# Past attention probabilities turned by VectorE and two DRAM transfers in place of TensorE transposes

## The diff under test

The scores of a group are stored with their columns in another order, (r j k) in place of (j r k): j is the page, r one of four runs of 32 keys in it, k the key in the run. The block mean is now read from PSUM ahead of the scaling. After the exponential VectorE transposes the 128x1024 array in 32x32 blocks in place. SyncE then stores the whole array to a DRAM tensor by one transfer (512 KB) and reads it back by four (128 KB each, each to 32 partitions), so that keys lie on partitions; both stand in SyncE's order of weight loads. The value quads read the result per sequence. Only the 128x128 block of the new tokens still goes through TensorE. ScalarE (before it overwrites the scores with memory scores) and VectorE (before own-pair products) wait for the transfers too.

```diff
 bank uses: pTa0, pTb0, pTa1, pTb1 removed
@@ TensorE
-            mm = pe.matmul(bk(name)[32 * e:32 * e + 32, :], probs[:, 32 * e:32 * e + 32], page[b][e][:],
+            mm = pe.matmul(bk(name)[32 * e:32 * e + 32, :], probs[:, e, :], page[b][e][:],
...
-            pe.wait_ge(s_exp, 2 * L + 1)
-            probs_T(L, 0, "a", 0)
-            probs_T(L, 0, "b", 1)
             w_in_half(21)
-            probs_T(L, 0, "n", 2)
+            probs_T(L, 0)
...
-                    for part in "ab":
-                        drained(f"pT{part}{G}.{L}")
-                value_quad(L, Q_V + n, PT[:, j, :], f"oG{G}.{L}", j == 0, j == 7)
+                    pe.wait_ge(past_moved, 64 * (2 * L + G + 1))
+                value_quad(L, Q_V + n, PT_by_seq[:, :, j, :], f"oG{G}.{L}", j == 0, j == 7)
...
                 if n == 20:
-                    pe.wait_ge(s_exp, 2 * L + 2)
-                    probs_T(L, 1, "a", 0)
-                    probs_T(L, 1, "b", 1)
-                    probs_T(L, 1, "n", 2)
+                    probs_T(L, 1)
@@ ScalarE
-            past_probs(L, 0, "a")
-            past_probs(L, 0, "b")
...
                 if n == 6:
                     act.wait_ge(ms_max, L + 1)
+                    act.wait_ge(past_moved, 64 * (2 * L + 1))
@@ VectorE
-                blk = S[:, G, 512 * half:512 * half + 512]
-                dve.tensor_scalar(blk, bk(nm), SC_MOBA, None, ALU.mult).then_inc(emptied_of(nm), 1)
+                blk = S_by_rows[G][:, :, 4 * half:4 * half + 4, :].rearrange("p r j k -> p j r k")
+                dve.tensor_reduce(col(16 + 20 * G + 2 * half, 2), bk(nm).rearrange("p (b k) -> p b k", b=2), AX.X, ALU.add)
+                dve.tensor_scalar(blk, bk(nm).rearrange("p (j r k) -> p j r k", j=4, r=4), SC_MOBA, None, ALU.mult)\
+                    .then_inc(emptied_of(nm), 1)
                 wait(empty(nm))
-                step(dve.tensor_reduce(col(16 + 20 * G + 2 * half, 2), blk.rearrange("p (b k) -> p b k", b=2), AX.X, ALU.add))
...
+            def turn_blocks(G):
+                dve.wait_ge(s_exp, 2 * L + G + 1)
+                dve.transpose(S[:, G, 0:PAST], S[:, G, 0:PAST]).then_inc(past_turned, 1)
...
             sample_gating()
+            turn_blocks(0)
...
                 if n == 18:
                     new_probs(1)
+                    turn_blocks(1)
@@ SyncE
+        def move_blocks(L, G):
+            sp.wait_ge(past_stored, 16 * (2 * L + G + 1))
+            if G:
+                sp.wait_ge(quad_used, QUADS * L + Q_V + 8)
+            for r in range(4):
+                sp.dma_start(PT_by_seq[32 * r:32 * r + 32].rearrange("k e j m -> k e (j m)"),
+                             past_rows[G].rearrange("(e k) (r m) -> r k e m", e=4, r=4)[r]).then_inc(past_moved, 16)
+
+        def store_blocks(L, G):
+            sp.wait_ge(past_turned, 2 * L + G + 1)
+            if L:
+                sp.wait_ge(past_moved, 64 * (2 * L + G - 1))
+            sp.dma_start(past_rows[G], S[:, G, 0:PAST]).then_inc(past_stored, 16)
...
                 load(b + n)
+                if n == U_GA + 3:
+                    store_blocks(L, 0)
+                if n == U_GA + 5:
+                    move_blocks(L, 0)
+                if n == step_unit(19) + NR - 1:
+                    store_blocks(L, 1)
+                if n == step_unit(20) + NR - 1:
+                    move_blocks(L, 1)
```

More of the change, by code:

```diff
@@ L228, in layer @@
         u += [("kS0", 0), ("vr0", 2), ("vr1", 3), ("kS1", 1),
-              ("vr2", 2), ("newS", 2), ("nT", 2), ("kS2", 0), ("ln1", 3), ("ln2", 3), ("pTa0", 2), ("pTb0", 3),
-              ("pTn0", 1), ("kS3", 1), ("vn0", 2), ("vn1", 3), ("sgu01", 3)]
+              ("vr2", 2), ("newS", 2), ("nT", 2), ("kS2", 0), ("ln1", 3), ("ln2", 3), ("pTn0", 1), ("kS3", 1), ("vn0", 2), ("vn1", 3), ("sgu01", 3)]
         for n in range(HEADS + 2):
@@ L241, in layer @@
             u += [(f"PT{n - 1}", 1)] if 1 <= n <= HEADS else []
-        u += [("pTa1", 0), ("pTb1", 1), ("pTn1", 2), ("oT0", 0), ("oG1", 3), ("oT1", 0)]
+        u += [("pTn1", 2), ("oT0", 0), ("oG1", 3), ("oT1", 0)]
         return [(f"{n}.{L}", b) for n, b in u]
@@ L355, in build @@
     new_PT = [PT[:, 8, :], new_PT1[:]]
+    past_rows = nc.dram_tensor("past_probs_rows", (2, P, PAST), F32, kind="Internal").ap()
+    PT_by_seq = PT[:, 0:8, :].rearrange("p j m -> p (j m)").rearrange("p (e j m) -> p e j m", e=4, j=8)
+    S_by_rows = [S[:, g, 0:PAST].rearrange("p (r j k) -> p r j k", r=4, j=8) for g in range(2)]
     PB = 2048
@@ L411, in build @@
     xg_ready, last_chunk = sem("x_gain_ready"), sem("last_tile_first_chunk")
+    past_turned, past_moved = sem("past_probs_blocks_turned"), sem("past_probs_blocks_moved")
+    past_stored = sem("past_probs_blocks_stored")
     p_max, p_exp, p_nrm = sem("row_max"), sem("probs_exp"), sem("probs_normal")
@@ L700, in mix, with probs_T @@
             gates(L, spatial)
[L702 to L710, removed]
+        def probs_T(L, G):
+            pe.wait_ge(new_scaled, 2 * L + G + 1)
+            transposes(f"pTn{G}.{L}", [S[:, G, PAST:PAST + P]], [bk(f"pTn{G}.{L}")[:, 0:P]])
         def branch(j):
@@ L812, in gates @@
                     for t in range(2):
-                        value_quad(L, Q_MV + 2 * i + t, mem_pt[:, 2 * i + t, :], f"mo{i}.{L}", t == 0, t == 1)
+                        value_quad(L, Q_MV + 2 * i + t, mem_pt[:, 2 * i + t, :].rearrange("p (e r) -> p e r", e=4), f"mo{i}.{L}", t == 0, t == 1)
                 if n in (12, 13):
@@ L1096, in mix @@
             slot(12)
-            past_probs(L, 0, "a")
-            past_probs(L, 0, "b")
             slot(13)
             take(v + 13, 0, cq[:, 0:2, :], ACT.Copy)
-            past_probs(L, 0, "n")
+            new_probs_T(L, 0)
             rows_out("vn", rows_a, 0)
@@ L1107, in mix, with new_probs_T @@
             gates(L)
-        def past_probs(L, G, part):
-            nm = f"pT{part}{G}.{L}"
+        def new_probs_T(L, G):
+            nm = f"pTn{G}.{L}"
             wait(fill(nm))
[L1112 to L1117, removed]
+            act.activation(new_PT[G], bk(nm)[:, 0:P], ACT.Copy).then_inc(emptied_of(nm), 1)
         def high(j, src):
@@ L1182, in gates @@
                 if n == 20:
-                    for part in "abn":
-                        past_probs(L, 1, part)
+                    new_probs_T(L, 1)
                 if n == 30:
@@ L1478, in select @@
                 for n in range(4):
-                    i = dve.tensor_scalar(S[:, G, n * 256:(n + 1) * 256], S[:, G, n * 256:(n + 1) * 256], col(b + 14 + n), None,
-                                          ALU.add)
+                    pages = S_by_rows[G][:, :, 2 * n:2 * n + 2, :]
+                    i = dve.tensor_scalar(pages, pages, col(b + 14 + n), None, ALU.add)
                 step(i)
                 dve.tensor_reduce(col(b + 18), S[:, G, :], AX.X, ALU.max, negate=True).then_inc(s_max, 1)
+            def turn_blocks(G):
+                dve.wait_ge(s_exp, 2 * L + G + 1)
+                dve.transpose(S[:, G, 0:PAST], S[:, G, 0:PAST]).then_inc(past_turned, 1)
             def new_probs(G):
@@ L1579, in memory_queries @@
                 i.then_inc(qbd_ready, 1)
-            gates(L, select, memory_queries, new_probs)
+            gates(L, select, memory_queries, new_probs, turn_blocks)
         def y_low(L, j, nth, src):
@@ L1587, in y_low, with gates @@
                 .then_inc(y_lo, 1)
-        def gates(L, select, memory_queries, new_probs):
+        def gates(L, select, memory_queries, new_probs, turn_blocks):
             def spatial(i):
@@ L1619, in own_pairs @@
                 dve.wait_ge(quad_used, QUADS * L + last_quad)
+                dve.wait_ge(past_moved, 64 * (2 * L + 1 + i // 3))
                 products = pair_products[i]
```

## The program it belongs to

```python
past_k = cache_k[l, page_table].reshape(dec_b, past_len, MOBA_HEADS, MOBA_HEAD_DIM)
past_v = cache_v[l, page_table].reshape(dec_b, past_len, MOBA_HEADS, MOBA_HEAD_DIM)
...
def token_mixing(xn, pos, mem_k, mem_v, past_k, past_v, ...):
    h = xn @ w_in
    a_u, a_v, b_q, b_k, b_v, c_q, gates = jnp.split(h, IN_SPLITS, axis=-1)
    ...
    y_b = moba_attention(q, pos, k_all, v_all).reshape(bsz, t_len, MOBA_DIM)
    ...
    merged = g_a * (y_a @ w_a) + g_b * (y_b @ w_b) + g_c * (y_c @ w_c)
    return merged @ w_o, k, v, v_n

# in moba_attention, for each query, with the kept blocks of 256 keys and the own block
    s = jnp.einsum('bthd,bhtjsd->bhtjs', qc, kg).astype(jnp.float32) * scale
    s = jnp.where(ok, s, MASK_VALUE)
    p = jax.nn.softmax(s.reshape(s.shape[:3] + (-1,)), axis=-1).reshape(s.shape)
    return jnp.einsum('bhtjs,bhtjsd->bthd', p.astype(vg.dtype), vg)
```

## The kernel as it stood

| | before |
|---|---|
| median time | 1482.95 us (1482.04 to 1483.36, 3 runs) |
| profiled execution: time, span | 1482.88 us, 1481.2 us |
| granted TensorE clock | 0.999 |
| TensorE busy | 1470.8 us (99%) |
| VectorE busy | 908.4 us (61%) |
| ScalarE busy | 700.4 us (47%) |
| GpSimd busy | 114.4 us (8%) |
| DMA | 316.15 MB, mean 213 GB/s |

### Its profile

The page is one execution under the profiler, slowest core; times in us unless marked ns, Lnnn a source line. Parts: engine busy times, 40 slices in busy tenths (PEclk is TensorE's granted clock), DMA queues, the critical chain, the costliest instruction groups (busy, mean ns, idle before and its releaser), DMA issues. The chain is left out here.

```text
span 1481.2 us, 28612 instructions
## 1 busy us (share of the span) xinstructions
PE 1470.8 (99%) x11982; PEld 1416.8 (96%) x11982; DVE 908.4 (61%) x1216; ACT 700.4 (47%) x924; POOL 114.4 (8%) x193
## 2 busy tenths in 40 slices
PE   9999999999999999999999999999999999999998
PEld 8999999999888999999999999999998889999998
DVE  7676446676754776654476664566676547755543
ACT  6554335456643454443453443444575435544442
POOL 0000001240022000000000000012300210000000
PEclk9999999999999999999999999999999999999999
DMA  7555659796697544455545556697966956444553
GB/s 249 189 180 191 188 169 327 260 350 236 213 374 277 171 164 164 164 164 159 170 165 169 180 185 193 206 309 264 373 242 204 384 197 194 169 158 170 154 167 96
DMA packets 107601, 316.15 MB, mean 213 GB/s; under 512 B 13712, under 2 KB 13968, under 8 KB 107344
## 3 DMA queue, kind: packets, MB, share of 16 engines
q1 hardware_dynamic: 94608, 273.46, 55.4%
q0 software_dynamic: 12576, 40.51, 7.6%
q10 hardware_dynamic: 288, 0.34, 0.1%
HBM read 306.14 MB, written 5.77 MB: 211 GB/s over the span
## 5 line engine op out<-in xcount | busy, mean ns | idle before, releaser
L1246 DVE TENSOR_TENSOR wlo<-wraw,whi 128x1024 fp32r<-128x1024 f32 (+2 forms) x445 | 511.7, 1155 | 481.7 <-ACT whi L898 480.1
L507 PE MATMUL res<-norm_hi,whi 128*128 128x288 f32 x2176 | 649.7, 299 | 1.4 <-DVE wlo L1369 0.4
L898 ACT ACTIVATE whi<-wraw 128x1024 fp32r<-128x1024 f32 (+2 forms) x445 | 438.9, 993 | 430.4 <-PE res L507 346.7
L507 PE MATMUL res<-norm_lo,whi 128*128 128x288 f32 x2176 | 641.9, 295 | 0.0
L507 PE MATMUL res<-norm_hi,wlo 128*128 128x288 f32 x2176 | 639.9, 294 | 0.0
L507 PEld LDWEIGHTS res<-norm_hi,whi 128*128 128x128 f32 x2176 | 407.8, 187 | 15.3 <-issue 9.4
L507 PEld LDWEIGHTS res<-norm_hi,wlo 128*128 128x128 f32 x2176 | 409.7, 188 | 0.0
L507 PEld LDWEIGHTS res<-norm_lo,whi 128*128 128x128 f32 x2176 | 408.6, 188 | 0.3
L507 PE MATMUL res<-h_hi,whi 128*128 128x288 f32 x1024 | 304.3, 297 | 0.8 <-DVE h_lo L1734 0.8
L507 PE MATMUL res<-h_lo,whi 128*128 128x288 f32 x1024 | 302.1, 295 | 0.0
L507 PE MATMUL res<-h_hi,wlo 128*128 128x288 f32 x1024 | 301.3, 294 | 0.0
(11 more groups left out here) (227 smaller groups left out, 1016.9 us busy)
## 6 DMA issues: line engine op xcount, KB each, us to landing
wraw<-in_ffn_w SPq DMA_DIRECT2D x239, 512.0 KB, 3.5
wraw<-in_w_in SPq DMA_DIRECT2D x96, 512.0 KB, 5.5
wraw<-in_ffn_w SPq DMA_DIRECT2D x32, 384.0 KB, 3.2
page_Q<-in_cache_k POOLq DMA_DIRECT2D x48, 256.0 KB, 7.8
page_Q<-in_cache_k SPq DMA_DIRECT2D x40, 256.0 KB, 5.9
page_Q<-in_cache_v SPq DMA_DIRECT2D x40, 256.0 KB, 5.5
wraw<-in_w_mem_kv SPq DMA_DIRECT2D x16, 512.0 KB, 3.5
page_Q<-in_cache_v POOLq DMA_DIRECT2D x32, 256.0 KB, 6.6
```

The costliest lines, as they stand in the source:

```text
L507: mm = pe.matmul(res[:, 2 * s + c, 0:n], w_, m_, start=begin and k == 0 and j == 0, stop=end and k == kh - 1 and j == 2)
L898: act.activation(whi[n % NH][:, 0:kh, :], wraw[n % NR][:, 0:kh, :], ACT.Copy).then_inc(hi_done, 1)
L1246: dve.tensor_tensor(wlo[n % NR][:, 0:kh, :], wraw[n % NR][:, 0:kh, :], whi[n % NH][:, 0:kh, :].bitcast(F32), ALU.subtract).then_inc(lo_don ...
```

## On the chip

| | before | after |
|---|---|---|
| median time, 6 runs each | 1482.93 us | 1497.61 us (1496.72 to 1498.60) |
| profiled execution: time, span | 1482.88, 1481.2 us | 1498.60, 1497.0 us |
| granted TensorE clock | 0.999 | 0.993 |
| TensorE busy | 1470.8 us | 1472.5 us |
| DMA | 316.15 MB | 320.33 MB |

What follows compares the result with a forecast made beforehand. TensorE was taken to bound the kernel everywhere, busy 99% of the span. Removing transposes saves 3.3 us, giving 1479.6 us; waits of about 3.3 us per layer add 6.6, giving 1486.2 us, range 1479.4 to 1491.0.

Steps and rivals of the forecast that it cites:

- what goes away: 32 TensorE transposes, eight per group in each layer: 2 x (0.79 + 0.87) = 3.3 us saved, 1479.6 us if nothing waits.
- where the danger lay: Transfer chain before the value quads: group 0 has tens of microseconds; group 1's reads land near 455, TensorE waits about 3.3 us per layer.
- the store: Group 1's store of the turned probabilities to DRAM: 5.5 us taken, below 6.1 to 7.8, as SyncE's pause drains its queue.
- Late weight loads: Weight loads held back behind group 1's store land later as well, but the same TensorE wait covers most of that.
- the term for the reads: Group 1's four reads back from DRAM: 6 us behind two weight units, and 1.5 us for issuing.
- no term for the clock: Any new wait of TensorE was taken to lengthen the span in full; no cost of a lower clock was included.

## Afterwards

### Why the prediction was wrong

I had forecast 1486.2 us, with a range up to 1491.0; measured were 1497.6 us, from 1482.9.

- **The main cause.** TensorE bounds the kernel, and in each layer it stood still before the first value quad of the second group of sequences, 6.1 and 6.8 us, because the four reads that bring the turned probabilities back from DRAM landed late. They share the DMA engines with 2 MB of value pages that GpSimd issues in the same 5 us, and with 1 MB of weights ahead of them. With only those pages held back in both layers until the reads had landed, the reads took 2.8 to 3.4 us in place of 7.1 to 9.7 (layer 0), both waits vanished, and the kernel took 1481.0 us, 0.999 of the time before the change.
- **Right: what goes away.** I took 3.3 us for the 32 transposes of TensorE, from 0.79 us for eight plus a gap. With the pages held back TensorE was busy for 1467.2 us, against 1470.8 before the change, 3.6 us less.
- **Right: where the danger lay, and the store.** I said that the first group has time enough and the second has not. With only the first group moved by transfers the kernel took 1483.0 us, the same as before. The store was taken at 5.5 us and landed in 5.5 and 5.6. The ground given for that, a queue drained by SyncE's pause, does not hold: the DMA engines moved 383 to 410 GB/s while the store was in flight. So this figure was right in part by luck. Late weight loads were expected to hide behind the same wait, and did: no new wait for a weight unit shows.
- **Wrong: the term for the reads.** For the four reads I allowed 6 us for landing and 1.5 for issuing, on the ground that SyncE's pause would drain its queue. From first issue to TensorE's start passed 11.3 us in layer 0 (446.73 to 457.99), and 11.8 in layer 1. The pause of SyncE had emptied nothing that mattered: GpSimd goes on issuing, and the engines were full (386 GB/s from 440 to 452 us). So the term is short by 3.8 us in layer 0; that the turn was done 0.8 us sooner than taken gives a little back. The waits are 12.9 us where I had 6.6. That is 6.3 us of the miss of 11.4.
- **Wrong: no term for the clock.** The forecast took a wait of TensorE to cost its own length and no more. During the standstill the granted clock fell from 1.00 to 0.50, the level of 1.2 GHz, and the work behind it, from the first value quad to the matmul behind the fourth, ran slowly: 12.13 us against 10.30 in layer 0 and 12.85 against 10.30 in layer 1, 4.4 us together. With filler matmuls through the whole wait the clock stayed at 1.00 and that stretch took 10.29 us. The Trainium skill, page "TensorE: Matmul & The Clock Gate", section "What's actually happening", says that the throttled state is the default and activity releases it; these rows agree.
- **Missing: a small new wait.** In front of the transposes of the layer norm's rows TensorE now waits for VectorE, 0.8 and 0.5 us, probably since its own work ends sooner. This eats most of what the first group saved.
- **The sum after the fact.** 1482.9 - 3.3 (transposes) + 12.9 (waits for the reads) + 4.4 (clock) + 1.3 (wait for VectorE) = 1498.2 us, against 1497.6.
- **What was not the cause.** I first held the two hops in series to be it, the store and then the reads. With the reads issued about 4 us earlier, on data already in DRAM, the kernel still took 1496.8 us: they landed at the same point. Larger pieces in the reads, 4 KB in place of 1 KB, brought 1496.3 us, so the pieces explain about 1.3 us of the 12.9. With the reads both freed from that wait and placed ahead of the two weight units in SyncE's order the kernel took 1492.1 us: those weights count for some 3.5 us a layer, but even without them TensorE waited 6.4 us for the reads in all.
- **On sharing.** The Trainium skill, page "DMA: Bandwidth & Descriptors", section "Issuing engines are not separate DMA queues", says that transfers run on the same 16 engines and interleave, whoever issues them. The trace agrees: transfers issued by GpSimd decided when those of SyncE landed.
- **Open.** From 452 to 456 us the DMA engines were fully busy but moved only 303 and 227 GB/s, against some 390 before. With reads in 4 KB pieces the dip was there too (279, 248 and 313 GB/s from 450 to 456 us), and with the pages held back the engines still moved only 201 GB/s at a share of 0.78 while the reads were in flight (446.6 to 451.5 us). So the low rate goes with the reads, and not with the pages. Whether it comes from four transfers that each write 32 partitions, or from where their rows lie in DRAM, was not tried.

### What to carry to other kernels

When a transfer is put on the critical path, look at what all issuers send in its stretch, not only at the queue that carries it; holding back a page load that isn't needed for 10 us made a slower kernel (1497.6 us) a slightly faster one (1481.0, ratio 0.9990 with a 95% interval up to 0.9999). Whether holding them back would help the kernel before the change as well was not tried. If TensorE may stand still for several microseconds, add the slower work behind the standstill to the sum: here it was a third of the wait itself (4.4 against 12.9 us). A cut of TensorE's work pays only as far as its suppliers were ahead of it: half of this change saved 1.7 us of transposes and no measurable time.

### What the runs showed of the hardware

- The same four reads of 128 KB landed in 2.5 to 3.8 us where the DMA engines had room (first group), in 2.8 to 4.3 us with the pages held back (second group), and in 7.1 to 10.4 us in full engines. Issued earlier into them, they took up to 12.4 us. The median landing times of other transfers in the same stretch before the change, 6.1 to 7.8 us, were too low for a chain that waits for the slowest of four.
- TensorE's granted clock read 1.00 in the first 2 us of standstill (452 to 454), 0.76 in the next 2, 0.50 from 456 to 460, and 1.00 again from 462, after work had come back at 458.
- An f32 matmul of 128x128 has two rows in the trace and takes 0.226 us in a row of such (12.67 us for 56); a transpose of an f32 block of that size has one row and takes 0.10 us (0.79 us for eight). VectorE turns 128x1024 f32 in 32x32 blocks in 1.24 us.
